# Moving the feed-forward's gated activations by 192 bytes (or 320) in SBUF

## The edit

Four offsets change, nothing else. The gated activations of block 1 move up by 192 bytes; in block 2 the high part moves down by 320 bytes and the low part up by 192. All four then begin at `W_LINE + 448`, that is at `W_LINE - 64` modulo 512, like `x_t_hi`.

```diff
-        hs_hi = sb("hs_hi", [P, TAIL, S], F32R, at=hgrn + 7 * one)
-        hs_lo = sb("hs_lo", [P, TAIL, S], F32R, at=hgrn + 8 * one)
+        hs_hi = sb("hs_hi", [P, TAIL, S], F32R, at=hgrn + 7 * one + 192)
+        hs_lo = sb("hs_lo", [P, TAIL, S], F32R, at=hgrn + 8 * one + 192)
...
-        hs2_hi = sb("hs2_hi", [P, TAIL, S], F32R, at=gl_at + 2 * one)
-        hs2_lo = sb("hs2_lo", [P, TAIL, S], F32R, at=gl_at + 4 * one)
+        hs2_hi = sb("hs2_hi", [P, TAIL, S], F32R, at=gl_at + 2 * one - 320)
+        hs2_lo = sb("hs2_lo", [P, TAIL, S], F32R, at=gl_at + 4 * one + 192)
```

## The computation

```python
# block 1, each of 2 layers
ffn = (jax.nn.silu(x @ w_ffn_gate[l]) * (x @ w_ffn_up[l])) @ w_ffn_down[l]      # D_FF = 2816
x = layer_norm(ALPHA * x + ffn, ln2_g[l], ln2_b[l])
...
# block 2, each of 2 layers
a = depthwise_conv(h @ w_ffn_gate, conv_w, conv_b)
x = x + (jax.nn.gelu(a) * (h @ w_ffn_up)) @ w_ffn_down
```

## Where the time went without the edit

| read by the matmul | before, modulo 512 |
|---|---|
| weights `w_hi`, `w_lo` | W_LINE |
| `x_t_hi`, `x_t_lo`, `o_t_hi`, `o_t_lo` | W_LINE - 64 |
| gated activations, both blocks | W_LINE + 256 |
| `n_t_hi`, `n_t_lo`, `pe_hi`, `pe_lo` (small) | W_LINE + 256 |

### One profiled run, no edit

One profiled execution on the slowest core, in us unless ns is written; L12 is line 12 of the kernel. 1 busy time (PEld: TensorE's weight loads), 2 busy tenths in 40 slices (PEclk: granted clock), 3 DMA queues, 4 the chain that ended last, 5 costly groups with the idle time before them and its releaser, 6 DMA issues.

```text
span 1724.4 us, 30143 instructions
## 1 busy us (share of the span) xinstructions
PE 1648.5 (96%) x11354; PEld 1504.7 (87%) x11354; DVE 1170.8 (68%) x1601; ACT 921.3 (53%) x1576; POOL 441.8 (26%) x184
## 2 busy tenths in 40 slices
PE   8889999999988999999999999999899999999997
PEld 6878799989887899978899989999788999889996
DVE  5787754457786545476784877666758856777667
ACT  5664554446645544465555564444756555554445
POOL 2212122212121322224511132222235211222222
PEclk9999999999999999999999999999999999999999
DMA  9432455646523655546333455665564333556653
GB/s 332 157 121 94 164 198 184 199 147 210 162 78 122 220 191 189 188 159 214 111 104 105 141 197 182 214 190 178 165 211 150 111 99 118 175 203 198 208 183 127
DMA packets 82563, 288.74 MB, mean 167 GB/s; under 512 B 9051, under 2 KB 11908, under 8 KB 81924
## 3 DMA queue, kind: packets, MB, share of 16 engines
q1 hardware_dynamic: 77352, 272.58, 47.7%
q10 hardware_dynamic: 5084, 14.37, 2.5%
HBM read 284.81 MB, written 2.11 MB: 166 GB/s over the span
## 4 chain that ended last, share of the span: by engine, by line
PE 61%; DVE 8%; ACT 2%; issue 2%; DVEq 0%; ACTq 0%
PE bank L721 28%; PE bank L738 25%; DVE w_lo L687 2%; PE bank L1295 2%; PE bank L1276 1%; PE bank L1267 1%; ACT w_hi L683 1%; PE bank L766 1%; PE bank L1255 1%; PE bank L775 0%; PE bank L1308 0%; DVE qk L2529 0%; PE bank L911 0%; DVE x_t_lo L2613 0%; PE bank L919 0%
## 5 line engine op out<-in xcount | busy, mean ns | idle before, releaser
L687 POOL TENSOR_TENSOR w_lo<-raw,w_hi 128x1024 fp32r<-128x1024 f32 x146 | 375.7, 2573 | 1173.2 <-ACT w_hi L683 1173.2
L687 DVE TENSOR_TENSOR w_lo<-raw,w_hi 128x1024 fp32r<-128x1024 f32 x364 | 559.2, 1560 | 154.6 <-ACT w_hi L683 152.8
L683 ACT ACTIVATE w_hi<-raw 128x1024 fp32r<-128x1024 f32 x510 | 520.1, 1052 | 104.3 <-PE bank L721 44.5
L721 PE MATMUL bank<-x_t_hi,w_hi 128*128 128x256 f32 x1984 | 322.5, 285 | 4.9 <-ACT gl L1431 2.6
L721 PE MATMUL bank<-x_t_hi,w_lo 128*128 128x256 f32 x1984 | 314.3, 281 | 0.0
L721 PE MATMUL bank<-x_t_lo,w_hi 128*128 128x256 f32 x1984 | 313.6, 281 | 0.0
L721 PEld LDWEIGHTS bank<-x_t_hi,w_hi 128*128 128x128 f32 x1984 | 274.6, 190 | 16.9 <-issue 5.4
L721 PEld LDWEIGHTS bank<-x_t_lo,w_hi 128*128 128x128 f32 x1984 | 269.4, 190 | 0.0
L721 PEld LDWEIGHTS bank<-x_t_hi,w_lo 128*128 128x128 f32 x1984 | 269.1, 190 | 0.0
L738 PE MATMUL bank<-w_hi,x_t_hi 128*128 128x512 f32 (+3 forms) x448 | 134.9, 384 | 8.2 <-issue 5.8
L738 PE MATMUL bank<-w_hi,x_t_lo 128*128 128x512 f32 (+3 forms) x448 | 132.5, 379 | 1.7 <-DVE x_t_lo L1963 1.7
(11 more groups left out here) (390 smaller groups left out, 2122.7 us busy)
## 6 DMA issues: line engine op xcount, KB each, us to landing
raw<-stream SPq DMA_DIRECT2D x511, 512.0 KB, 4.4
rows<-rows ACTq DMA_DIRECT2D x4, 1024.0 KB, 4.7
gain<-rows ACTq DMA_DIRECT2D x8, 512.0 KB, 4.2
hv_p<-hv_dram ACTq DMA_DIRECT2D x14, 256.0 KB
x<-x_in SPq DMA_DIRECT2D x2, 512.0 KB, 5.0
bias_r<-rev_dram SPq DMA_DIRECT2D x1, 1024.0 KB, 6.9
hv_dram<-hv ACTq DMA_DIRECT2D x2, 512.0 KB, 8.0
y_out<-x SPq DMA_DIRECT2D x2, 512.0 KB, 2.7
```

What stands on the lines that cost most here:

```text
L683: self.eng.activation(w_hi[:, i, :], raw[:, i, :], ACT.Copy).then_inc(hi_done.sem, 1)
L687: self.eng.tensor_tensor(w_lo[:, i, :], raw[:, i, :], w_hi[:, i, :].bitcast(F32), ALU.subtract).then_inc((lo_pool if self.part == "pool" e ...
L721: mm = pe.matmul(target, a[:, i, w0 + kt * P:w0 + (kt + 1) * P], b[:, k0 + kt, :], start=kt + k == 0, stop=k == 2 and kt == kts - 1)
```

## On the chip

Run time went down by 0.51%.

The changed kernel takes 1715.43 us (median of 5 runs, 1708.90 to 1718.73) against 1724.62 (median of 5, 1722.15 to 1726.14): 9.2 us less, ratio 0.9949 with a 95% interval of 0.9928 to 0.9971. The forecast was 11.5 us less. The profiled execution took 1718.73 us, with a span of 1716.9.

What follows compares the result with a forecast made beforehand. TensorE was taken to bound the feed-forward by matmul count times start-to-start distance. Two layers of block 1 (2.6 us) and block 2 (3.2) gave 11.5 us less, 1724.6 to 1713.1; range 1710 to 1721.5, its likeliest case 1710 to 1717.

Steps and rivals of the forecast that it cites:

- The gait as what can change: Feed-forward: TensorE never waits, so only start-to-start distance can change; gates and ups at 117.8 ns (slow) or 113.3 (fast).
- Rival 3: Whole change: no effect of the addresses on downs or gates, time stays 1724.6 us; chance 0.05.
- Rivals 1 and 4: Feed-forward: 1, gait stays slow, only dearer downs, 1726.9 us, chance 0.13; 4, downs stay unsettled at 235 ns, 1733.4, 0.06.
- Rival 2: Feed-forward: one block flips to the fast gait, the other doesn't; 1720.6 us (block 1) or 1719.4 (block 2); chance 0.14.
- A group of 48: 48 gate and up matmuls behind a down: 5.654 us slow becomes 5.469 fast, a gain of 0.185 us.
- A down: 12 matmuls of line 738 on the gated activations: 2.2 ns more each, 2.75 us per 12 instead of 2.72.
- The 144: 144 matmuls of line 721 at the end of block 2's feed-forward: 16.96 us before, a gain of 0.61.
- Block 1 per layer: Block 1's feed-forward: 17 groups gain 3.15 us, less 0.58 for 22 downs, so 2.6 us a layer.
- Block 2 per layer: Block 2's feed-forward: 17 groups gain 3.15 us, the 144 matmuls 0.61, less 0.58 for downs, so 3.2 a layer.
- the entry from the slow gait: First down behind slow gates: enters on the 389 ns step, leaves on 394 and flips the gait; not in the trace.
- My argument on a raster: Gates and downs: all distances close on a 6.67 ns raster, so 48 slow matmuls or a down keep their raster point.
- The rule of the last step: Handover from line 738 to 721: last matmul of 394 ns makes the gates fast, 389 slow; 392 unseen.

Runs made afterwards that it cites:

- the runs with one block: Only block 1's or only block 2's two tensors moved, against the kernel before: 1717.50 us (ratio 0.9967) and 1717.88 us (0.9964).
- the run with ten matmuls: Changed kernel with the last two of twelve matmuls left out in the 72 downs inside the steps: 1689.26 us, a single run.
- 64 above: All four tensors 64 bytes above the weights modulo 512, against the kernel before: 1722.97 us against 1723.58, ratio 0.9996.
- the weights' place: All four tensors at the same place modulo 512 as the weights, against the kernel before: 1723.06 us against 1726.08, ratio 0.9989.
- 128 below: All four tensors 128 bytes below the weights, against the kernel before: 1723.72 us against 1726.08, ratio 0.9981.

## Afterwards

### Why the prediction was right, and where not

**The gait as what can change: right.** Apart from the new wait in block 2, only distances moved in the feed-forward. Rival 3, no effect, is refuted for these shapes: 68 groups are 0.187 us shorter each, 12.7 us, by offsets that change no instruction. Rivals 1 and 4 are too: no block stayed slow, and at the full clock downs of 2.80 us came only first in block 1. Rival 2 needed the blocks to differ, and each flips by itself, as the runs with one block show. Rival 3 was what I drew from the Trainium skill's page "TensorE: Matmul & The Clock Gate", section "Step-by-step: what each phase is for": TensorE has two independent SBUF read ports, one for the streaming operand and one for LDWEIGHTS. This case's runs don't agree with my conclusion that an offset then costs nothing (5.65 against 5.47 us); whether the ports themselves are independent they don't show.

**The terms.** (The sum in the prediction, 2 x 2.6 + 2 x 3.2, is 11.6 as printed and 11.5 with the unrounded 2.57 and 3.18.) A group of 48: forecast 5.469 and 0.185 less, measured 5.47, and by start times 5.466 and 0.187 less. A down: forecast 2.75, measured 2.747. The 144: forecast 16.35, measured 16.35. Block 1 per layer: forecast 2.6, measured 2.60 and 2.58. Block 2 per layer: forecast 3.2, measured 2.96 and 2.86.

**The term that was mis-sized** is the end of block 2. I took 0.61 us for the 144 matmuls, and they gave it, but nearly half went into a new wait of the downs behind them, 0.31 us a layer, 0.6 in all. That accounts for 11.5 against 11.0. The cover was judged by shares (VectorE from 69% to 70%), not at the place where the slack was smallest, 0.40 us ahead of down 21.

**The step that failed** is the entry from the slow gait: "If that is the 389 step of the rotation too, the down enters on 389, leaves on 394, and the first down flips the gait". The first down flips it, but not by this way. In block 1 it never enters the rotation: 400 and then 397 ns, 2.80 us instead of 2.75, and 392 only at the last. In the run with ten matmuls the entry from slow gives yet another sequence (2.31 us against 2.28). My argument on a raster assumed that the offset on the raster is all that a matmul inherits, and that the three steps are the only ones. The raster gave the right outcome for a wrong reason. That was luck, and the prediction's chance of 0.13 for rival 1 was the price of not knowing. Why such a down leaves the slow gait stays open.

**The rule of the last step: right in direction, too narrow.** I had steps 389 and 394, and "leave on 392" open. Over all runs, by durations of the last matmul in front of a group: behind 389 every group was slow, behind 395 and more every one fast, behind 393 fast except in three that stand beside a held-up matmul or a change of clock. 392 goes both ways, slow 64 above (229 or 230 ns) and fast behind the first down (231 ns). The distance to the group's first start sorts them somewhat better: up to 228 ns all slow, from 232 ns on all fast, 229 to 231 both. As that distance and the last duration are nearly one number, this is a sign by which to tell the gait, not a cause that was shown.

**The size.** The forecast for the median was 1713.1, and 1715.4 came: 0.6 us is the wait, and the rest is within the spread from run to run. The prediction set a us or two on low-clock stretches; the five runs of one kernel lie 9.8 us apart, for which the clock accounts in part. Whether the faster feed-forward itself brings more of them stays open. Five profiled executions in which all groups are fast (in one of them all but one) had a clock of 0.981, 0.981, 0.982, 0.981 and 0.988; of those with slow groups the kernel before had 0.985, but the layouts at the weights' place and 128 below also had 0.982 and 0.981. That speaks against it and doesn't settle it.

### What to carry to other kernels

When two stretches of the same instruction, shape and clock differ by some per cent, read the last durations of what stands in front of each before looking at traffic: here a difference of 4 to 9 ns in one matmul went with 0.19 us of the next 48. The place of the stationary operand in SBUF is a knob with no instruction behind it, worth trying at a few values and on one operand at a time, and to be judged by the group behind as well as by the stretch itself. And where TensorE gets faster, look for the place with the least slack on the other engines, not at their share.

### What was not expected of the hardware

- A matmul with 128 columns stationary and 512 moving took 226.7 ns start to start with its stationary operand 0 or 256 bytes above the moving one modulo 512 (only the stationary one was ever moved), 228.9 at 64 below, 231 at 128 below (2.78 us for 12), 232 to 233 at 64 above, and 233.3 behind the slow gait at 64 below, all at a granted clock of 1.00.
- The pace is a state that a stretch takes from the one in front and keeps: 144 matmuls in a row, 16.96 us or 16.35, without drifting from one to the other.
- It can live in a loop of two. With 64 above or 128 below, or with ten matmuls to a down at 64 below, slow and fast groups alternate through a feed-forward, with exceptions beside waits.
- Mixing places in one down (high and low tensors apart) gave the shortest groups, 5.449 us by start times against 5.466: behind a 395 two matmuls of 280 and 279 ns and one of 277 pass before the group settles at 276, behind a 393 five of 280 to 285.
